# Dilated attention: where the first two triples' exponentials and the second triple's weights stand in the order of work

**Profile.** The page is one execution under the profiler, slowest core; times in us unless marked ns, Lnnn a source line. Parts: engine busy times, 40 slices in busy tenths (PEclk is TensorE's granted clock), DMA queues, the critical chain, the costliest instruction groups (busy, mean ns, idle before and its releaser), DMA issues.

```text
span 4319.3 us, 67486 instructions
## 1 busy us (share of the span) xinstructions
PE 4240.2 (98%) x24940; PEld 3881.8 (90%) x24940; DVE 2501.7 (58%) x3662; ACT 1574.3 (36%) x2079; POOL 2529.4 (59%) x1276
## 2 busy tenths in 40 slices
PE   7999999999999999999999999999989999999998
PEld 7878788888887877888899999999989999999998
DVE  5422443455535433897477777777762467766655
ACT  5222333333334433222344444444433332333332
POOL 5333344444443444444588888887008898898773
PEclk9999999999999999999999999999999999999999
DMA  7695566666667874233355555555365799999983
GB/s 251 203 382 170 152 202 186 192 187 189 190 189 225 269 228 136 88 97 120 118 123 136 132 123 135 131 134 133 122 214 175 274 342 336 333 345 349 346 297 108
DMA packets 574119, 870.50 MB, mean 202 GB/s; under 512 B 85648, under 2 KB 423952, under 8 KB 556944
## 3 DMA queue, kind: packets, MB, share of 16 engines
q1 hardware_dynamic: 401536, 591.47, 42.9%
q0 software_dynamic: 77824, 134.52, 11.7%
q10 hardware_dynamic: 94608, 142.52, 9.3%
HBM read 784.55 MB, written 218.04 MB: 232 GB/s over the span
## 4 chain that ended last, share of the span: by engine, by line
PE 80%; issue 9%; POOL 6%; DVE 2%; DMA 2%; ACT 1%; ACTq 0%; POOLq 0%; DVEq 0%; SPq 0%
PE banks L2076 18%; PE banks L2077 18%; PE banks L2078 18%; PE banks L2413 7%; PE banks L2414 7%; PE banks L2412 7%; POOL w_lo L682 4%; POOL w_lo L738 1%; PE banks L2277 1%; DMA arena<-expert_rows_scratch,constants 1%; POOL constants L720 0%; DVE arena L1391 0%; DMA constants<-gelu_scratch 0%; PE banks L2372 0%; DMA w_raw<-w_u 0%
## 5 line engine op out<-in xcount | busy, mean ns | idle before, releaser
L2076 PE MATMUL banks<-x_hi,w_hi 128*128 128x512 f32 (+1 forms) x4800 | 1777.0, 370 | 29.9 <-DVE x_lo L1997 13.2
L2077 PE MATMUL banks<-x_lo,w_hi 128*128 128x512 f32 (+2 forms) x4928 | 1798.3, 365 | 0.0
L2078 PE MATMUL banks<-x_hi,w_lo 128*128 128x512 f32 (+1 forms) x4800 | 1761.4, 367 | 0.0
L682 POOL TENSOR_TENSOR w_lo<-w_raw,w_hi 128x1024 fp32r<-128x1024 f32 x364 | 898.7, 2471 | 1436.3 <-ACT w_hi L752 1232.3
L752 ACT ACTIVATE w_hi<-w_raw 128x1024 fp32r<-128x1024 f32 x612 | 644.8, 1058 | 1070.2 <-PE banks L2078 1000.1
L2076 PEld LDWEIGHTS banks<-x_hi,w_hi 128*128 128x128 f32 x4800 | 904.8, 188 | 144.6 <-DVE x_lo L1997 14.9
L2077 PEld LDWEIGHTS banks<-x_lo,w_hi 128*128 128x128 f32 x4928 | 931.4, 189 | 104.5 <-issue 1.2
L2078 PEld LDWEIGHTS banks<-x_hi,w_lo 128*128 128x128 f32 x4800 | 904.7, 188 | 109.7
L705 POOL DMA_INDIRECT gate_matrix_scratch<-arena,constants x384 | 741.5, 1931 | 116.9 <-issue 116.9
L738 POOL TENSOR_TENSOR w_lo<-w_raw,w_hi 128x1024 fp32r<-128x1024 f32 x252 | 611.0, 2433 | 133.6 <-ACT w_hi L752 131.3
L2414 PE MATMUL banks<-x_hi,w_lo 128*128 128x256 f32 x1664 | 470.8, 283 | 0.0
(11 more groups left out here) (291 smaller groups left out, 4527.1 us busy)
## 6 DMA issues: line engine op xcount, KB each, us to landing
expert_rows_scratch<-w_v SPq DMA_DIRECT2D x256, 512.0 KB, 5.2
w_raw<-w_u SPq DMA_DIRECT2D x256, 512.0 KB, 3.7
w_raw<-w_v SPq DMA_DIRECT2D x256, 512.0 KB, 5.1
w_raw<-w_in SPq DMA_DIRECT2D x200, 512.0 KB, 3.7
gelu_scratch<-arena ACTq DMA_DIRECT2D x126, 256.0 KB, 2.5
gate_matrix_scratch<-early_mix_or_one_hots SPq DMA_DIRECT2D x16, 1536.0 KB, 9.7
constants<-gelu_scratch ACTq DMA_DIRECT2D x128, 192.0 KB, 6.3
early_mix_or_one_hots<-gate_matrix_scratch ACTq DMA_DIRECT2D x32, 768.0 KB, 10.7
```

What stands on the lines that cost most here:

```text
L682: nc.gpsimd.tensor_tensor(wlo[s][:], raw[s][:], whi[s][:], ALU.subtract).then_inc(w_lo_made, 1)
L2076: M.matmul(out, whi[s][:, k], h, start=f, stop=False)
L2077: M.matmul(out, whi[s][:, k], l, start=False, stop=False)
L2078: ins = M.matmul(out, wlo[s][:, k], h, start=False, stop=e)
```

**Old kernel.**

- median of 3 runs: 4317.9 us (4313.56 to 4325.45)
- profiled execution, own time: 4321.06 us
- its span: 4319.3 us
- mean granted TensorE clock: 0.992
- TensorE matmul busy: 4240.2 us (98%)
- VectorE busy: 2501.7 us (58%)
- ScalarE busy: 1574.3 us (36%)
- GpSimd busy: 2529.4 us (59%)

**Computes.**

```python
def dilated_group_attn(q, k, v, slopes, dilation, n_side):
    ...
        s = jnp.einsum('bhqd,bhqkd->bhqk', qb, kb).astype(jnp.float32) * scale + bias[None, :, None, :]
        s = jnp.where(valid[None, None], s, -1e30)
        lse = jax.nn.logsumexp(s, axis=-1)
        p = jnp.exp(s - lse[..., None]).astype(v.dtype)
        o = jnp.einsum('bhqk,bhqkd->bhqd', p, vb)
        return o, lse
...
def token_mixer(h, mem_n, w_in, b_gate, lb_f, lb_b, g_hg, w_mem_kv, w_up, w_out):
    proj = h @ w_in
    ...
    alpha = jax.nn.softmax(jnp.stack(lses, axis=0), axis=0)
    o_dil = jnp.concatenate(
        [alpha[gi][..., None].astype(h.dtype) * outs[gi] for gi in range(len(DIL_GROUPS))], axis=1)
```

**Patch.** ScalarE takes the exponentials of the first triple after the eighth chunk's copy-out and the weights' high part behind it, and those of the second triple ahead of its wait for the ninth chunk; before, both stood behind the ninth chunk. VectorE makes the second triple's weights ahead of the third group's values instead of behind the first triple's turned weights. TensorE's order and GpSimd's are as before.

```diff
-    dve = ["slopes"] + maxima(0) + values(0) + maxima(1) + weights(0) + values(1) + values(2)
+    dve = ["slopes"] + maxima(0) + values(0) + maxima(1) + weights(0) + values(1) + weights(1) + values(2)
...
             for i in range(DIL_S):
                 first = C_D + i * N_D
-                for c in range(N_DIL):
-                    n = first + c
-                    ahead(n, 0, 2, 0)
-                    chunk_ready(n, 0, 2)
-                    if c == 0:
-                        dd.wait_iterations(act, i)
-                    A.activation(in_order(qkv[:, c // 3, c % 3]), by_class(acc[n % 2]), ACT.Copy,
-                                 scale=0.125 if c < 3 else 1.0).then_inc(acc_free, 1)
-                    ahead(n, 0, 2, 1)
                 def exponentials(q):
...
-                exponentials(0)
-                exponentials(1)
+                for c in range(N_DIL):
+                    n = first + c
+                    ahead(n, 0, 2, 0)
+                    if c == 8:
+                        exponentials(1)
+                    chunk_ready(n, 0, 2)
+                    if c == 0:
+                        dd.wait_iterations(act, i)
+                    A.activation(in_order(qkv[:, c // 3, c % 3]), by_class(acc[n % 2]), ACT.Copy,
+                                 scale=0.125 if c < 3 else 1.0).then_inc(acc_free, 1)
+                    ahead(n, 0, 2, 1)
+                    if c == 7:
+                        exponentials(0)
...
                 maxima(1)
                 weights(0)
                 values(1)
+                weights(1)
                 values(2)
...
-                    if q + 1 < len(TRIPLES):
+                    if q and q + 1 < len(TRIPLES):
                         weights(q + 1)
```

More of the change, by code:

```diff
@@ L212, in dil_names @@
         pe += [f"pv{q // 2}{g}" for g in range(3)] if q % 2 else []
-        dve += [f"ev{q}0"] + ([f"od{q // 2 - 1}"] if q and q % 2 == 0 else []) + (weights(q + 1) if q + 1 < n else []) + (maxima(q + 2) if q + 2 < n else [])
+        dve += [f"ev{q}0"] + ([f"od{q // 2 - 1}"] if q and q % 2 == 0 else []) + (weights(q + 1) if q and q + 1 < n else []) + (maxima(q + 2) if q + 2 < n else [])
         act += [f"ev{q}1", f"ev{q}2"] + (exps(q + 2) if q + 2 < n else [])
```

**Outcome.** Run time stayed within half a per cent, down by 0.22%.

The kernel after takes 4309.18 us (median of 17 runs, 4304.13 to 4316.30) against 4317.90 us before; the ratio is 0.9978 with a 95% interval of 0.9971 to 0.9984. That is 8.7 us less, with an interval from 6.9 to 12.5 us, on a forecast of 11.4.

A forecast was written before the change was run, and what follows sets the result against it. TensorE was taken to set the pace where the change acts. Savings of 2.8 + 2.7 us in the first block and 2.7 + 2.7 + 0.5 us in the second, some 11.4 us, gave 4306.5 us from 4317.9, range 4299 to 4314.

The forecast's parts named there:

- Where it acts, and that the moved work is free: Ninth projection chunk, first block: TensorE busy 11.00 of 11.00 us; moved exponentials and weights fit VectorE's and ScalarE's free time.
- The waits: Second triple's transposes: TensorE's waits for scaled weights, 2.8 us in the first block and 2.7 us in the second, vanish.
- The clock: Half chunk behind the transposes: low clock costs 2.7 us per block, plus 0.5 us for second-block transposes; clock stays up.
- Why TensorE had to wait: Second triple's transposes wait 2.8 and 2.7 us because exponentials, weights and copies queue up behind the last chunk.
- The other side: Both blocks: TensorE eats its lead over loaded weights, waits for loads at low clock, ends near 4332 us; slower 0.04.
- Its milder way: Behind the second triple's transposes the clock falls anyway, leaving about 5.5 us of gain; called likelier, no separate chance given.

**Why the prediction was right in direction and place, and too large in one term.**

The main cause of the measured 8.7 us: TensorE, which sets the pace there, no longer stands idle for 2.7 us in each of the two blocks ahead of the second triple's transposes, and no longer runs the matmuls behind that gap at the lower clock. From the third triple's scores to the fourth triple's it takes 7.78 us in each block after the change, and about 12.15 us in two of three traces of the kernel before: 4.37 us per block, 8.7 us in all. In the first trace of that kernel, from which the prediction was made, it takes 13.66 and 13.30 us.

**Where it acts, and that the moved work is free.** The prediction took TensorE as the bound there and the exponentials and weights as work that fits beside the last projection chunks. That held: in 11 us of the ninth chunk ScalarE went from 1.25 to 4.42 us busy, and TensorE stayed busy for all 11.

**The waits.** Some 2.8 and 2.7 us of wait were to vanish. They did: the timeline of the kernel after has no idle time ahead of these transposes in either block, and with a wait of 2.8 us put back per block the kernel took 4318.33 us, as much as before within the interval.

**The clock: right in kind, mis-sized.** The prediction put 5.9 us of its 11.4 on the lower clock, 2.7 in the first block and 3.2 in the second, read from one execution in which the half chunk behind the gap ran at a mean granted clock of 0.67. For that execution the total is right: against it the kernel after saves 5.88 and 5.52 us in the two intervals, 11.4 in all. By block it is 3.1 and 2.8 us: the half chunk takes 8.3 us from its first matmul at 307.19 us and not 8.2, and the second block's 1.54 us for six transposes was set against 0.66 and 0.69 us, which are for four and two of them (six take 0.87 us at full speed). But two further traces of the unchanged kernel have the same waits and a shorter time at half speed, with intervals of 12.14 to 12.18 us in place of 13.66 and 13.30. There the clock costs 12.15 - 7.78 - 2.7 = 1.7 us per block, 3.3 us in all and not 5.9. With this term the sum is 5.4 + 3.3 = 8.7 us. Over all the kernels that were traced, five executions had such waits, and the longer half speed came in one of them. That is too few to know its share, and the interval of the measured gain, 6.9 to 12.5 us, does not shut out 11.4 us by itself. That one execution was 3.2 us above the kernel's median (4321.06 against 4317.90 us), which fits, but other stretches move an execution's time as much: the profiled execution of the kernel after, with none of this half speed, was 7.1 us above its own median. The Trainium skill ("TensorE: Matmul & The Clock Gate", "What's actually happening") says that what the clock gate looks at runs freely and does not start with the kernel, so that the moment of the change differs from run to run; this case agrees that it differs, with 13.66 and 12.18 us for the same instructions behind the same wait, though by more than the 500 ns either way that the section gives. That the free running is the reason here, no run shows.

**Why TensorE had to wait: only partly as told.** The prediction blamed the queue of exponentials, weights and copies behind the last chunk. That queue alone is worth little, 0.54 us of wait per block. With the kernel before left as it is and only GpSimd's low part of one set of weights moved to a later place, the wait fell to 0.54 us, the low clock went and the kernel took 4310.91 us, 6.9 us less. The larger cause was that VectorE's three scalings, 0.88 us otherwise, took 3.03 us while GpSimd's 2.3 us instruction ran, and this made a wait of about half a microsecond one of 2.7 us with the low clock behind it. With the exponentials alone moved (4314.31 us) the first block escaped that collision, by 0.02 us, and was nearly repaired, and the second hit it again and was not: 8.36 against 12.12 us. With the weights alone moved ahead (4311.75 us) the scaling ended before GpSimd began, took 0.88 us, and left waits of 1.12 and 0.84 us for a later copy. The Trainium skill ("SBUF — State Buffer", "SBUF: two separate sides") describes the pair of ports that GpSimd shares with some of VectorE's instructions as an exclusive lock, held for a whole instruction, on which the other waits. The trace agrees: the scaling that began at 481.77 us lasted until 484.80 us, past the end of GpSimd's instruction (481.79 to 484.13 us), and one of its three instructions alone took the delay, 2.64 us where this form otherwise takes 0.49 us. This is VectorE from 481.7 to 485 us in the kernel before (busy us, mean ns):

```profile
L1544 DVE TENSOR_SCALAR arena<-arena,small 128x512 f32<-128x512 f32 x1 | 2.6, 2639 | 0.0
```

That the change took the waits away although their larger cause was another is not foresight: earlier weights have time to spare for a stretched scaling as well as for a queue.

**The collision was hidden, not removed.** In the kernel after VectorE's work for the second triple's weights still meets GpSimd in both blocks: in the first the scaling, in the second the small instruction just ahead of it (line 1542), which takes 2.36 us in place of 0.23. VectorE's timeline, then GpSimd's:

```profile
299.04 3.02 DVE L1546 TENSOR_SCALAR arena<-arena,small 128x512 f32<-128x512 f32 x3
...
471.27 2.36 DVE L1542 TENSOR_SCALAR small<-small 128x3 f32<-128x3 f32 x1
```

```profile
299.31 2.46 POOL L682 TENSOR_TENSOR w_lo<-w_raw,w_hi 128x1024 fp32r<-128x1024 f32 x1 [4.07 <-ACT w_hi L752]
...
471.21 2.40 POOL L682 TENSOR_TENSOR w_lo<-w_raw,w_hi 128x1024 fp32r<-128x1024 f32 x1 [3.47 <-ACT w_hi L752]
```

The scaling takes 3.02 us in the first block too, but ends at 302.06 us, and TensorE turns the second triple only at 305.48 us. That is what the change's distance buys: either part alone leaves a wait (0.54 and 2.69 us with the exponentials alone, 1.12 and 0.84 us with the weights alone), both together leave none.

**The other side.** The prediction's way to a slower kernel, TensorE eating up its lead over the loaded weights, did not come: the kernel after shows no wait of TensorE from 266 to 325 us or from 444 to 512 us. Its milder way, that the clock falls anyway, did not come either: the granted clock is 1.00 in the stretch behind the transposes, in both blocks.

**What to carry to other kernels.**

Price a wait of TensorE together with the time at the lower clock behind it, but take the clock's share from several executions: the waits repeated within 0.2 us here and the clock's share fell by nearly half. Ask of a late result whether its instruction was stretched before blaming its place in the queue; the same instructions at their usual duration, a few lines above, show it. Where an instruction of VectorE was stretched by one of GpSimd, either put distance between it and its consumer or move GpSimd's to where the stretched result is not waited for; here these gave 8.7 and 6.9 us, which the times do not tell apart.

**What the runs showed of the hardware that was not expected.**

Ahead of the second triple's transposes, over all eight traces, a wait of TensorE of 0.54 to 1.12 us left the granted clock at 1.00 in all five places where it stood alone, and waits of 2.68 to 2.83 us, in one piece or as 1.2 and 1.6 us close together, came with half speed in all nine. Taken as the time from the third to the fourth triple's scores less 7.78 us and less the wait, that half speed cost 1.6 to 1.7 us in seven of the nine, and 3.1 and 2.8 us in the two of the first trace of the kernel before.

GpSimd does not stretch every instruction of VectorE that it meets. With the weights alone moved ahead, VectorE's copy of a turned triple from TensorE's output ran inside GpSimd's instruction (303.84 us, against 303.64 to 306.01 us) and took its usual 0.68 us.
